# Channel mixer of a decoder layer as seven half-size products (Strassen's scheme), in two passes through DRAM

**Profiler page.** How to read it: one execution, slowest core, us unless ns; L and a number is a source line. 1 busy time by engine, 2 the same in 40 slices (tenths; PEclk the granted TensorE clock), 3 DMA queues, 4 the chain that set the end, 5 groups by cost and what they waited for, 6 DMA issues and landing times.

```text
span 2002.2 us, 27360 instructions; the slowest of 8 cores (1972.6 to 2002.2 us)
## 1 busy us (share of the span) xinstructions
PE 1871.7 (93%) x9451; PEld 901.9 (45%) x9612; DVE 1135.2 (57%) x1498; ACT 627.7 (31%) x997; POOL 223.0 (11%) x215
## 2 busy tenths in 40 slices
PE   4999999985576999999999999999999999999998
PEld 1455666642232444444444444444444444444443
DVE  5777898744454677777776624334251525343344
ACT  2334676664352243333333312112030302111120
POOL 4443555410000000000010100000000000000000
PEclk8888999997797999999999999999999999999999
DMA  9924444485674643345449981202020111212011
GB/s 150 144 85 96 129 127 111 135 147 155 200 164 86 147 130 95 100 111 126 119 130 197 155 176 43 64 21 85 0 97 9 64 43 45 61 35 71 22 64 43
DMA packets 156631, 199.33 MB, mean 100 GB/s; under 512 B 56000, under 2 KB 128576, under 8 KB 153040
## 3 DMA queue, kind: packets, MB, share of 16 engines
q1 hardware_dynamic: 82816, 134.91, 20.7%
q0 software_dynamic: 62544, 49.03, 18.5%
q10 hardware_dynamic: 11136, 13.64, 2.0%
HBM read 167.79 MB, written 70.39 MB: 119 GB/s over the span
## 4 chain that ended last, share of the span: by engine, by line
PE 83%; DMA 9%; DVE 3%; issue 2%; ACT 1%; SPq 1%; POOL 0%; DVEq 0%; ACTq 0%; POOLq 0%
PE ps L1375 22%; PE ps L1385 22%; PE ps L1184 10%; PE ps L269 7%; PE ps L1207 5%; PE ps L262 3%; PE ps L252 3%; PE ps L1162 3%; PE ps L1192 3%; DMA bias<-bias_t 2%; DMA h_scratch<-xh 2%; DMA xT<-xT 2%; PE ps L1195 1%; PE ps L867 1%; DMA rec_scratch<-dcp 1%
## 5 line engine op out<-in xcount | busy, mean ns | idle before, releaser
L1375 PE MATMUL ps<-hT,wup 128*128 128x512 bf16 x2008 | 441.2, 379 | 3.4 <-DVE xh L1320 1.3
L1385 PE MATMUL ps<-wdn,a 128*128 128x512 bf16 x2007 | 441.2, 379 | 2.2
L1375 PEld LDWEIGHTS ps<-hT,wup 128*128 128x128 bf16 x2048 | 200.3, 98 | 243.1 <-issue 1.7
L1385 PEld LDWEIGHTS ps<-wdn,a 128*128 128x128 bf16 x2048 | 200.4, 98 | 241.6
L1396 DVE SCALAR_TENSOR_TENSOR a<-ps,sq 128x512 bf16<-128x512 f32 x256 | 173.8, 689 | 179.3 <-ACT sq L1418 178.7
L1418 ACT ACTIVATE sq<-ps 128x512 f32<-128x512 f32 x256 | 152.7, 597 | 283.7 <-PE ps L1375 275.4
L1404 DVE SCALAR_TENSOR_TENSOR xh<-xh,ps 128x512 f32<-128x512 f32 x64 | 44.0, 688 | 340.0 <-PE ps L1385 318.8
L1184 PE MATMUL ps<-xTb,wgt 128*128 128x512 bf16 x1007 | 230.4, 379 | 0.9
L269 PE MATMUL ps<-xT,wqk 128*128 128x512 bf16 x738 | 184.5, 395 | 1.9
L1184 PEld LDWEIGHTS ps<-xTb,wgt 128*128 128x128 bf16 x1024 | 100.3, 98 | 120.7
L1426 ACT ACTIVATE rstd<-mv 128x1 f32<-128x1 f32 x32 | 6.5, 203 | 452.7 <-DVE mv L1258 452.7
(11 more groups left out here) (169 smaller groups left out, 2002.8 us busy)
## 6 DMA issues: line engine op xcount, KB each, us to landing
xh<-x SPq DMA_DIRECT2D x32, 512.0 KB, 4.5
h_scratch<-xh SPq DMA_DIRECT2D x32, 512.0 KB, 2.9
xh<-h_scratch SPq DMA_DIRECT2D x32, 512.0 KB, 3.5
out<-xh SPq DMA_DIRECT2D x32, 512.0 KB, 2.6
v_scratch<-VSt ACTq DMA_DIRECT2D x24, 384.0 KB, 2.7
VV<-v_scratch SPq DMA_DIRECT2D x6, 1536.0 KB, 12.8
xTb<-xT POOLq DMA_DIRECT2D x8, 1024.0 KB, 11.3
wup<-w_up POOLq DMA_DIRECT2D x8, 1024.0 KB, 28.7
```

Source lines behind the costliest of these rows:

```text
L1375: m = e.matmul(bank[k % 8], wup[k // 4][:, kc, (k % 4) * 128:(k % 4 + 1) * 128], hT[b % 2][:, kc, :], start=kc == 0, stop=kc == 7)
L1385: m = e.matmul(bank[i], a1[:, kc, t * 128:(t + 1) * 128], wdn[oh * 4 + kc // 8][:, kc % 8, :], start=kc == 0, stop=kc == 31)
```

**Old kernel.**

| | us |
|---|---|
| time, median of 3 executions (lowest to highest) | 1996.24 (1986.51 to 1997.43) |
| the profiled execution: span of its slowest core (core 2) | 2002.2 |
| spans of the eight cores in that execution | 1972.6 to 2002.2 |
| PE busy / DVE busy / ACT busy / POOL busy | 1871.7 / 1135.2 / 627.7 / 223.0 |
| from 1109.2 us on (first up matmul): channel mixer | 893 |
| last matmul ends / span ends | 1993.4 / 2002.2 |

**Computes.**

```python
D_MODEL = 1024; SEQ = 4096; D_FF = 4 * D_MODEL
...
        mix = (gate_ssm * (y_ssm @ w_ssm_proj[l]) + gate_attn * (y_attn @ w_attn_proj[l])) @ w_out[l]
        h = layer_norm(ALPHA * h + mix, ln1_g[l], ln1_b[l])

        # channel mixer: squared-ReLU MLP
        ff = jnp.square(jax.nn.relu(h @ w_up[l])) @ w_down[l]
        h = layer_norm(ALPHA * h + ff, ln2_g[l], ln2_b[l])
```

**Modification.** The channel mixer becomes two passes. The up pass goes over four superblocks of 1024 tokens, and in each over 16 groups. A group takes a 2x2 split of the weight (two halves of 512 inner rows by two columns of 128) against a 2x2 split of the tokens and makes seven products of four matmuls in place of eight, into four PSUM banks. Three sums of weights (`join_up`), kept beside the quarters in `Wt`, and four of tokens (`TH`, one in place) are made on the chip, by GpSimd for the first ones and by VectorE for the rest. ScalarE copies partial results out of PSUM, VectorE joins them, ScalarE takes the relu of three of the four quarters and GpSimd squares those, VectorE does both for the fourth; the result goes to `a_scratch` in DRAM. In the last superblock the down weights are loaded over the up weights and joined (`join_down`). The down pass has 16 units of two token tiles; each loads four quarters of the activations (`RA`), VectorE makes four sums of them, TensorE makes seven products of 16 matmuls, and VectorE adds the residual and the products in several steps, then the norm. The weights arrive in a layout cut into quarters on the host, and the loads follow it.

```diff
-    wup_d = dram_in("w_up", [D, DFF])
-    wdn_d = dram_in("w_down", [DFF, D])
+    wup_d = dram_in("w_up", [16, 128, 4, 512])
+    wdn_d = dram_in("w_down", [16, 128, 4, 512])
...
+    a_d = nc.dram_tensor("a_scratch", [4, 4, 128, 4, 16, 128], BF16, kind="Internal").ap()
...
-    hT = [sb(f"hT{i}", (62, 78)[i] * KB, [8, 512], BF16) for i in range(2)]
-    wup = [sb(f"wup{i}", (102, 198, 6, 14, 22, 30, 70, 182)[i] * KB, [8, 512], BF16) for i in range(8)]
-    wdn = [sb(f"wdn{i}", (86, 94, 174, 150, 158, 190, 142, 166)[i] * KB, [8, 512], BF16) for i in range(8)]
-    a1 = sb("a1", 110 * KB, [32, 512], BF16)
+    WT_AT = (102, 6, 13, 20, 27, 78, 85, 92, 113, 134, 182, 190, 120, 127, 174, 54)
+    Wt = [sb(f"Wt{i}", o * KB, [7, 512], BF16) for i, o in enumerate(WT_AT)]
+    hT = [sb(f"hT{i}", (62, 38)[i] * KB, [2, 8, 512], BF16) for i in range(2)]
+    TH = [sb(f"TH{i}", (34, 198, 202)[i] * KB, [4, 512], BF16) for i in range(3)]
+    FS = [[sb(f"F{i}{j}", ((150, 142)[i] + 2 * j) * KB, [512]) for j in range(4)] for i in range(2)]
+    AO = [sb(f"AO{i}", (158, 166)[i] * KB, [4, 4, 2, 128], BF16) for i in range(2)]
+    RA = [sb(f"RA{i}", (62, 38)[i] * KB, [4, 16, 128], BF16) for i in range(2)]
+    SA = [[sb(f"SA{i}{j}", ((34, 198, 202), (142, 146, 150))[i][j] * KB, [16, 128], BF16) for j in range(3)] for i in range(2)]
+    xf = [sb(f"xf{i}", (158 + 4 * i) * KB, [D]) for i in range(4)]
+    lnf = [sb(f"lnf{i}", (154, 109)[i] * KB, [D]) for i in range(2)]
...
+    def load_up(e, i):
+        e.dma_start(out=Wt[i][:, 0:4, :], in_=wup_d[i]).then_inc(d_wt[i], 16)
+
+    def load_down(e, i):
+        e.dma_start(out=Wt[i][:, 0:4, :], in_=wdn_d[i]).then_inc(d_wt[i], 16)
+
...
+    def join(e, out, inp, done, n):
+
+        a11, a12, a22, a21 = inp
+        s1, s2, s4 = out
+        e.tensor_tensor(s1, a21, a22, ALU.add).then_inc(done, 1)
+        e.wait_ge(done, n + 1)
+        e.tensor_tensor(s2, s1, a11, ALU.subtract).then_inc(done, 1)
+        e.tensor_tensor(a21, a11, a21, ALU.subtract).then_inc(done, 1)
+        e.wait_ge(done, n + 2)
+        e.tensor_tensor(s4, a12, s2, ALU.subtract).then_inc(done, 1)
+
+    def join_up(e, i, done, n):
+        e.wait_ge(d_wt[i], landed(i, 1))
+        join(e, [Wt[i][:, j] for j in (4, 5, 6)], [Wt[i][:, j] for j in range(4)], done, n)
+
+    def join_down(e, i, n):
+
+        b11, b21, b22, b12, t1, t2, t4 = [Wt[i][:, j] for j in range(7)]
+        e.wait_ge(d_wt[i], landed(i, 2))
+        e.tensor_tensor(t1, b12, b11, ALU.subtract).then_inc(s_wv, 1)
+        e.wait_ge(s_wv, n + 1)
+        e.tensor_tensor(t2, b22, t1, ALU.subtract).then_inc(s_wv, 1)
+        e.tensor_tensor(b12, b22, b12, ALU.subtract).then_inc(s_wv, 1)
+        e.wait_ge(s_wv, n + 2)
+        e.tensor_tensor(t4, t2, b21, ALU.subtract).then_inc(s_wv, 1)
+
+    def tokens(sp):
+        h = hT[sp % 2]
+        return h[:, 0, 0:4], h[:, 0, 4:8], h[:, 1, 0:4], h[:, 1, 4:8]
 
...
+                for i in range(1, NP):
+                    load_up(e, i)
+                b11, b21, b12, b22 = tokens(0)
+                e.wait_ge(d_hT[0], 16)
+                e.wait_ge(d_hT[1], 16)
+                e.tensor_tensor(TH[0], b12, b11, ALU.subtract).then_inc(s_tp0, 1)
+                e.wait_ge(s_tp0, 1)
+                e.tensor_tensor(TH[1], b22, TH[0], ALU.subtract).then_inc(s_tp0, 1)
+                e.tensor_tensor(b12, b22, b12, ALU.subtract).then_inc(s_tp0, 1)
+                e.wait_ge(s_tp0, 2)
+                e.tensor_tensor(TH[2], TH[1], b21, ALU.subtract).then_inc(s_tp0, 1)
+                for i in range(3):
+                    join_up(e, i, s_wp, 4 * i)
+        for i in range(5, 12):
+            load_up(e, i)
+        for i in range(3, NP):
+            join_up(e, i, s_wp, 4 * i)
...
+        for G in range(NG):
+            m, sp = G % 16, G // 16
+            if G == 5:
+                e.wait_ge(s_hc, 32)
+                e.wait_ge(d_hs[2], 128)
+                e.wait_ge(d_hs[3], 128)
+                load_up(e, 15)
+            if sp == 3 and m:
+                e.wait_ge(s_pu, 7 * G)
+                load_down(e, m - 1)
+            ao, F = AO[G // 2 % 2], FS[G % 2]
+            if m % 2 == 0:
+                if G >= 4:
+                    e.wait_ge(d_ao[G // 2 % 2], 16 * (G // 4))
+                elif G == 2:
+                    e.wait_ge(d_hb[0], 224)
+                    e.wait_ge(d_hb[1], 224)
+            for j, q, f in ((0, 0, 0), (1, 3, 1), (2, 1, 2)):
+                src = F[f].rearrange("p (t c) -> p t c", t=4)
+                e.wait_ge(s_rh, 3 * G + j + 1)
+                e.tensor_tensor(ao[:, q, :, G % 2, :], src, src, ALU.mult).then_inc(s_rl, 1)
+        e.wait_ge(s_pu, 7 * NG)
+        load_down(e, 15)
+
...
+        for G in range(1, NG, 2):
+            sp, m = G // 16, G % 16 - 1
+            e.wait_ge(s_rl, 3 * (G + 1))
+            e.wait_ge(s_rq, G + 1)
+            dst = a_d[sp].rearrange("t p q m c -> p q t (m c)")[:, :, :, m * 128:(m + 2) * 128]
+            e.dma_start(out=dst, in_=AO[G // 2 % 2].rearrange("p q t m c -> p q t (m c)")).then_inc(d_ao[G // 2 % 2], 16)
+            if G in (19, 35):
+                e.wait_ge(s_pu, 7 * (G - 3))
+                e.wait_ge(s_th, 4 * sp)
+                load_hT(e, 2 * sp + 2)
+                load_hT(e, 2 * sp + 3)
...
+    def load_ra(e, u):
+        sp, t = u // 4, u % 4
         for i in range(2):
+            e.wait_ge(d_ao[i], 64 * (sp + 1))
+        e.dma_start(out=RA[u % 2].rearrange("p q m c -> p (q m c)"), in_=a_d[sp, t].rearrange("p q m c -> p (q m c)")).then_inc(d_ra[u % 2], 16)
+
...
+    def pe_up(e):
+        for G in range(NG):
+            sp, m = G // 16, G % 16
+            W, F = Wt[m], bank[G % 2 * 4:G % 2 * 4 + 4]
+            b11, b21, t3, b22 = tokens(sp)
+
+            def product(bk, plane, tok, fresh):
+                for kc in range(4):
+                    i = e.matmul(bk, W[:, plane, kc * 128:(kc + 1) * 128], tok[:, kc, :], start=fresh and kc == 0, stop=kc == 3,
+                                 skip_group_check=not fresh)
+                i.then_inc(s_pu, 1)
+
...
+            product(F[0], 0, b11, True)
+            joined(1)
+            joined_tokens(1)
+            product(F[1], 4, TH[0], True)
+            product(F[2], 1, b21, True)
+            joined(2)
+            joined_tokens(2)
+            e.wait_ge(s_au, 4 * G + 1)
+            product(F[0], 5, TH[1], False)
+            joined(4)
+            if m == 0:
+                e.wait_ge(d_hT[sp % 2 * 2 + 1], 16 * (sp // 2 + 1))
+            e.wait_ge(s_au, 4 * G + 2)
+            product(F[1], 6, b22, False)
+            joined_tokens(4)
+            product(F[3], 2, TH[2], True)
+            e.wait_ge(s_au, 4 * G + 3)
+            product(F[0], 3, t3, False)
+
+    def act_up(e):
+        def relu(G, f):
+            e.wait_ge(s_du, 4 * G + f + 1)
+            e.activation(FS[G % 2][f], FS[G % 2][f], AF.Relu).then_inc(s_rh, 1)
+
+        e.wait_ge(s_dm, 192)
+        for G in range(NG):
+            F, bk = FS[G % 2], bank[G % 2 * 4:G % 2 * 4 + 4]
+            e.wait_ge(s_pu, 7 * G + 1)
+            if G >= 2:
+                e.wait_ge(s_rl, 3 * (G - 2) + 1)
+            elif G == 1:
+                e.wait_ge(s_po, 64)
+            e.copy(F[0], bk[0]).then_inc(s_au, 1)
+            e.wait_ge(s_pu, 7 * G + 2)
+            if G >= 2:
+                e.wait_ge(s_rq, G - 1)
+            e.copy(F[3], bk[1]).then_inc(s_au, 1)
+            if G == 0:
+                sqrt_block(e, NB - 1)
+            else:
+                relu(G - 1, 2)
+            e.wait_ge(s_pu, 7 * G + 4)
+            if G >= 2:
+                e.wait_ge(s_rl, 3 * (G - 2) + 2)
+            e.copy(F[1], bk[0]).then_inc(s_au, 1)
+            relu(G, 0)
+            if 1 <= G <= 4:
+                cast(e, 27 + G)
+            relu(G, 1)
+            e.wait_ge(s_pu, 7 * G + 7)
+            if G >= 2:
+                e.wait_ge(s_rl, 3 * (G - 2) + 3)
+            e.copy(F[2], bk[0]).then_inc(s_au, 1)
+        relu(NG - 1, 2)
+
...
+    def dve_up(e):
+        for G in range(NG):
+            F, bk = FS[G % 2], bank[G % 2 * 4:G % 2 * 4 + 4]
+            sp, m = G // 16, G % 16
+            if m == 15 and sp < 3:
+                b11, b21, b12, b22 = tokens(sp + 1)
+            e.wait_ge(s_pu, 7 * G + 3)
+            e.wait_ge(s_au, 4 * G + 1)
+            e.tensor_tensor(F[0], bk[2], F[0], ALU.add).then_inc(s_du, 1)
+            if G < 4:
+                apply(e, 28 + G)
+            if 3 <= G < 16 - 2:
+                join_up(e, G + 2, s_wv, 4 * (G + 2 - NP))
+            if m == 15 and sp < 3:
+                for i in range(2):
+                    e.wait_ge(d_hT[(sp + 1) % 2 * 2 + i], 16 * ((sp + 1) // 2 + 1))
+                e.tensor_tensor(TH[0], b12, b11, ALU.subtract).then_inc(s_th, 1)
+            if G == 63:
+                e.wait_ge(d_ra[0], 16)
+                a11, a12, a22, a21 = [RA[0][:, j] for j in range(4)]
```

(249 more changed lines are left out.)

72 lines of the change are left out of this document (42 added, 30 removed).

**Estimate beforehand.** The prediction took TensorE as the limit from about 1109 us to the end: 1996 us before, less 110 for removed matmuls, plus 40 for losses, gives 1926 us, range 1893 to 1966.

**After the run.** The edit saved 1.5% of the run time.

The changed kernel takes 1966.02 us in the median of 5 executions, beside 1997.43 us for the kernel before in the same series: 0.9848 of it (95% interval 0.9812 to 0.9883). That is 30 us gained of the 110 us that the missing matmuls are worth.

A forecast was written before the change was run, and what follows sets the result against it.

The forecast's parts named there:

- 512 fewer matmuls, 110 us, all on the path: Channel mixer: seven half-size products in place of eight remove 512 of 4096 matmuls at 0.215 us, 110 us off TensorE's path.
- In the up stage the engines' work fits beside TensorE's 6.0 us a group: Up stage, per group of 28 matmuls: ScalarE 4.2 us, VectorE 3.4, GpSimd 4.2, all within TensorE's 6.0 us.
- VectorE needs 6.2 us in a group with weight sums: Up stage: a weight join of four operations, at most 0.69 us each, brings VectorE to 6.2 us, just over TensorE's 6.0.
- Three token boundaries, 12 us: Up stage: 2048-wide token joins put about 10 us into one group at three boundaries, which were given 12 us.
- The down stage, 24.1 us a unit, 8 us lost to a full VectorE: Down stage: VectorE's about 14 us plus joins of at most 10 us fill a 24.1 us unit; 8 us allowed.
- The seam, 10 us: Between up and down stages: the last weights land late, early products hide part of it, 10 us allowed.
- The way to the other side, VectorE overrunning each down unit: Slow joins overrun each down unit by 5 us (80 us), boundaries and seam cost 45: 2011 us; slower by over 0.5%: 0.07.
- 40 for all losses: Whole change: losses allowed were boundaries 12 us, crowded groups 10, down stage 8 and seam 10, summed to 40 us.
- the crowded groups of the up pass: Up stage: groups where a weight join brings VectorE to 6.2 us beside TensorE's 6.0; 10 us allowed.

**Why the prediction was wrong.**

The prediction was 1926 us (1893 to 1966); measured were 1966.02 us, faster, just outside the range, with under half of the gain. The main cause: **the first 16 groups of the up pass take 42 us more than the next 16 (143.6 us beside 101.4, means over the cores), because instructions stand in the wrong order in the engines' in-order queues, at three places, not because an engine is full.** TensorE needs 6.0 us a group. The second to fifth groups took 9.0, 9.2, 8.1 and 9.4 us, the seventh 29.2, and the tenth to fifteenth 7.2 each (means of the six cores whose matmuls are all on record): 12, 23 and 7 us too much, which is the 42. The stop in the seventh group and the 7.2 us turns went away when instructions were put in another order; the loss in the second to fifth groups stayed, and no run tried to remove it. Reordering alone, with all the work kept, brought the up pass from 448.2 to 429.1 us and the kernel from 0.985 to 0.978 of the time before; with the first two stores on ScalarE's queue (and the token loads plain, worth 3.5 us) the up pass came to 419.0 and the excess of the first 16 groups to 13 us.

- *512 fewer matmuls, 110 us, all on the path.* Right: 3584 matmuls are left, and the steady down pass runs 928 matmuls in 200 us, 0.2155 us each, the same as before.
- *In the up stage the engines' work fits beside TensorE's 6.0 us a group.* The sums held (ScalarE's relu 0.63 us, GpSimd's square 1.13, below the 1.39 taken), and this is still the step that failed. It added up each engine's work and priced what was over at 10 us; it did not follow what an instruction waits for while those behind it wait too. Three orders did the harm: the first store of the results behind two transposing loads and the last casts of the merge stage on SyncE's queue (a stop of 18 to 22 us on every core; 13 us of the up pass came back with the stores ahead of the transposes and 6 to 7 more with them on ScalarE's queue); the weight sums ahead of the addition that ScalarE's next steps need (a turn of 7.2 us in place of 6.2; 8 us came back); and, by the trace alone, the norm operations at the same place in four groups (7.4 us of waits).
- *VectorE needs 6.2 us in a group with weight sums.* Right by luck, two errors that cancel: with the sums set apart a turn takes 6.22 us with VectorE full, made of bf16 sums that are cheaper than assumed (0.42 us alone, not 0.69) and stretched by GpSimd's squares (up to 1.26 us, 0.87 in the mean).
- *Three token boundaries, 12 us.* About right: the second and third superblocks take 101.4 us in the mean for 96.5 at TensorE's pace, so about 5 us a boundary.
- *The down stage, 24.1 us a unit, 8 us lost to a full VectorE.* No such loss: from 1600 to 1940 us TensorE is full. The 2048-wide bf16 sums take 1.22 us each, not the 2.57 bounded from float rows.

```profile
1579.34 1.22 DVE L1129 TENSOR_TENSOR SA<-RA 128x2048 bf16<-128x2048 bf16 x1
```

  The Trainium skill, "VectorE: DVE Perf Modes", section "The perf-mode tier table", gives 1224 ns for this operation in bf16; the trace agrees.
- *The seam, 10 us.* Too small: the down pass takes 402 us for 386. On core 7 TensorE waits 8.3 us for the last weights and 4.2 us for VectorE, which waits for the residual's load, while the DMA engines are full (share 1.02, 302 GB/s); the matmuls behind both stops ran slower (31 from 1560 to 1580, at a granted clock of 0.66).
- *The way to the other side, VectorE overrunning each down unit.* It did not happen; VectorE is 73% busy there (146 of 200 us).

The account: 110 us removed, 62 lost in the up pass, 16 in the down pass and 1 to 2 at the start and the tail leave about 30, and 30 were measured. The prediction had allowed 40 for all losses, 10 of them for the crowded groups of the up pass, whose first 16 alone lost 42.

**What to carry to other kernels.**

Before adding busy times, walk one steady turn through each in-order queue and ask of each instruction what it holds up while it waits; then do the same for the first turns, where the old stage's last stores, casts and norms still stand in the same queues. A buffer's store belongs ahead of everything in its queue that waits for something slower. Work that a faster engine could hide is hidden only if it stands behind the instruction that others wait for. And a wait in plain sight is not yet a gain: taking it away at the merge (10 us of waiting, 2 without GpSimd's sums) moved the kernel by 0.002 of its time, within the noise, because the next wait, 7.7 us for a load, stood right behind it.

**What the runs showed of the hardware.**

- A VectorE operation with both operands in SBUF beside a GpSimd sum lasts until that sum has ended: 4.45 us for 0.69, 5.07 for 1.28; with the sums cut in four, 2.17 us at most. Operations that read one operand from PSUM kept their 0.68 to 0.69.
- A transposing load of 1 MB holds SyncE's queue for 5.3 us in the median of the changed kernel (4.2 to 9.3 over the eight cores), and two behind each other held it for 20.5 us with both reorderings (core 7); a plain load of the same bytes for 1.3 us in the median, and 4.9 at most.
- The long stop costs TensorE twice: after the 21.8 us on core 7 the next three products of four matmuls started about 1.70 us apart in place of 0.86, in a stretch with a granted clock of 0.53; from 1180 to 1200 us it was back at 1.00.
